# Turning the 32x32 inverses inside SBUF with two VectorE transposes, and fetching half of M earlier, in a hybrid decoder step

**Profiler page.** One profiled execution on the slowest core, in us unless ns is written; L12 is line 12 of the kernel. 1 busy time (PEld: TensorE's weight loads), 2 busy tenths in 40 slices (PEclk: granted clock), 3 DMA queues, 4 the chain that ended last, 5 costly groups with the idle time before them and its releaser, 6 DMA issues.

```text
span 714.1 us, 12312 instructions; the slowest of 8 cores (697.1 to 714.1 us)
## 1 busy us (share of the span) xinstructions
PE 632.7 (89%) x4249; PEld 581.2 (81%) x4249; DVE 389.0 (54%) x618; ACT 229.8 (32%) x499; POOL 120.5 (17%) x77
## 2 busy tenths in 40 slices
PE   1879896886989998988898999968889999999998
PEld 0478796676889987988888999835579999999998
DVE  0685499776554699962435233164645166666300
ACT  2534454442555604223433212123440122222100
POOL 0244132457453124130000001100000000000000
PEclk9999899797999999999999999969999888888889
DMA  7621031011112312489922224920006857787780
GB/s 188 170 60 31 29 102 32 0 61 63 60 60 72 107 64 59 130 236 261 339 78 88 89 89 151 297 91 1 0 1 197 271 178 244 246 251 248 229 266 34
DMA packets 49462, 92.39 MB, mean 129 GB/s; under 512 B 19773, under 2 KB 29549, under 8 KB 48890
## 3 DMA queue, kind: packets, MB, share of 16 engines
q1 hardware_dynamic: 43178, 86.09, 39.5%
q10 hardware_dynamic: 5904, 4.47, 1.9%
q0 software_dynamic: 320, 1.05, 0.4%
HBM read 81.71 MB, written 9.89 MB: 128 GB/s over the span
## 4 chain that ended last, share of the span: by engine, by line
PE 57%; DVE 20%; issue 8%; ACT 6%; DMA 4%; SPq 2%; POOL 1%; DVEq 0%; ACTq 0%; POOLq 0%
PE banks L268 30%; DVE px_acc L945 4%; PE banks L274 3%; PE banks L275 3%; PE banks L276 2%; DVE px_sq L951 2%; PE banks L1643 2%; DMA xT<-in_xT 2%; DVE px_term L1029 2%; PE banks L1314 1%; DVE hx L922 1%; DVE px_acc L943 1%; DMA inverses<-px_mblk 1%; PE banks L1270 1%; PE banks L618 1%
## 5 line engine op out<-in xcount | busy, mean ns | idle before, releaser
L274 PE MATMUL banks<-k_hH,px_hi 128*128 128x344 f32 x384 | 131.9, 344 | 0.9 <-POOL px_lo L664 0.9
L275 PE MATMUL banks<-k_hL,px_hi 128*128 128x344 f32 x384 | 124.9, 325 | 0.0
L276 PE MATMUL banks<-k_hH,px_lo 128*128 128x344 f32 x384 | 124.8, 325 | 0.0
L268 PE MATMUL banks<-ff_hf,ring 128*128 128x134 f32 x704 | 93.6, 304 | 2.3 <-DVE ff_hf L2016 2.3
L268 PEld LDWEIGHTS banks<-ff_hf,ring 128*128 128x128 f32 x704 | 93.4, 215 | 2.5 <-issue 2.5
L274 PEld LDWEIGHTS banks<-k_hH,px_hi 128*128 128x128 f32 x384 | 75.0, 195 | 3.8 <-issue 3.0
L275 PEld LDWEIGHTS banks<-k_hL,px_hi 128*128 128x128 f32 x384 | 74.5, 194 | 2.5 <-issue 1.8
L276 PEld LDWEIGHTS banks<-k_hH,px_lo 128*128 128x128 f32 x384 | 74.2, 193 | 0.0
L268 PE MATMUL banks<-k_hw,ring 128*128 128x134 f32 (+1 forms) x448 | 58.7, 289 | 2.4 <-ACT mr_rawq L1333 2.4
L664 POOL TENSOR_TENSOR px_lo<-k_raw_w,px_hi 128x1024 fp32r<-128x1024 f32 x16 | 46.2, 2886 | 80.6 <-ACT px_hi L748 80.4
L268 PEld LDWEIGHTS banks<-k_hw,ring 128*128 128x128 f32 x448 | 56.3, 199 | 2.9 <-issue 2.7
(11 more groups left out here) (328 smaller groups left out, 1012.4 us busy)
## 6 DMA issues: line engine op xcount, KB each, us to landing
ring<-in_w_win SPq DMA_DIRECT2D x88, 512.0 KB, 4.9
k_raw_w<-in_w_pre SPq DMA_DIRECT2D x17, 512.0 KB, 3.5
ring<-in_w_down SPq DMA_DIRECT2D x16, 512.0 KB, 4.6
xT<-in_xT SPq DMA_DIRECT2D x3, 1376.0 KB, 14.6
ring<-in_w_down SPq DMA_DIRECT2D x8, 384.0 KB, 4.0
keys<-px_kst SPq DMA_DIRECT2D x4, 516.0 KB, 2.7
at_kT<-keys SPq DMA_DIRECT2D x1, 2064.0 KB, 12.9
m_rows<-px_m ACTq DMA_DIRECT2D x8, 256.0 KB, 2.2
```

The lines of the kernel that those rows point to most:

```text
L268: ins = pe.matmul(out, k.ring[r][:, c * P:c * P + P], act(a), start=first and n == 0, stop=last and n == len(chunks) - 1)
L274: pe.matmul(out, w[0], a[0], start=start, stop=False)
L275: pe.matmul(out, w[0], a[1], start=False, stop=False)
L276: return pe.matmul(out, w[1], a[0], start=False, stop=stop)
```

**Starting point.**

| what | us |
|---|---|
| time, median of 3 runs | 714.25 (712.48 to 715.66) |
| the profiled execution: time | 715.64 |
| its span on the slowest core (core 1) | 714.1 |
| spans of the eight cores | 697.1 to 714.1 |
| TensorE busy on core 1 | 632.7 (89%) |
| VectorE, ScalarE, GpSimd busy | 389.0, 229.8, 120.5 |

**Task.**

```python
def gated_delta_chunked(q, k, v, beta, g, s0):        # c = 64 tokens a chunk
    ...
    kb = k * beta[..., None]
    m = jnp.where(strict, jnp.einsum('bhnid,bhnjd->bhnij', kb, k) * decay, 0.0)
    t_mat = lax.linalg.triangular_solve(eye + m, jnp.broadcast_to(eye, m.shape), left_side=True, lower=True)
    u = jnp.einsum('bhnij,bhnjv->bhniv', t_mat, vb)
    w = jnp.einsum('bhnij,bhnjd->bhnid', t_mat, kb * jnp.exp(gc)[..., None])
    ...                                                # a scan over the chunks

def trunk_layer(x, ...):
    h = rmsnorm(x, norm_mix)
    proj = h @ w_in                                    # all q, k, v and gates at once
    ...
    o_a, s_new = gated_delta_chunked(q_a, k_a, v_a, beta, g, s0)
    ...
    x = x + mixed @ w_o
    ...
    x = x + (jax.nn.silu(gate) * val) @ w_down
    return x, k_rows, v_b, s_new, conv_a_new, conv_f_new
```

**Modification.** The store of both layouts and the eight loads go. VectorE writes `packed[0]` and `packed[1]` straight from `inv` by two 32x32-block transposes (one reads `inv` with rows and columns swapped), in place of the copy into `mblk`. All who waited for the store or the loads now wait for one semaphore of these transposes. SyncE loads weight block 6 right behind it, then waits for the last projection and fetches the first half of M, and only then stores the last keys and loads weight blocks 7 and 8. The second half of M stays where it was in the order.

```diff
@@ sync, end of the first stage
-        sp.wait_ge(blk_ready, 1)
-        sp.dma_start(k.inv_dram[0], inv[:, :, :]).then_inc(blk_out, 16)
-        sp.wait_ge(blk_ready, 2)
-        sp.dma_start(k.inv_dram[1], mblk[:, :, :]).then_inc(blk_out, 16)
+        sp.wait_ge(turned, 1)
         load_window(k, sp, 6)
-        sp.wait_ge(blk_out, 32)
-        for n in range(2):
-            for b in range(P // BLK):
-                load_rows(n, b)
+        sp.wait_ge(slot_done[slot["vb3"][0]], slot["vb3"][1] + 1)
+        k.load_m(sp, 0)
         spill_keys(3)
         for i in range(RING_EARLY, RING_SOON):
             load_window(k, sp, i)
@@ scalar, last values
-                act.wait_ge(blk_out, 32)
+                act.wait_ge(*k.blocks_turned)
@@ vector, behind the last row of the inverse
-                    dve.sem_inc(blk_ready, 1)
-                    link(dve.tensor_copy(mblk[:, :, :], inv[:, :, :].rearrange("p j c -> p c j")))
-                    dve.sem_inc(blk_ready, 1)
+                    dve.transpose(k.packed[0][:, :, :].rearrange("p t j -> p j t"), inv[:, :, :].rearrange("p i j -> p j i"))
+                    dve.transpose(k.packed[1][:, :, :].rearrange("p t j -> p j t"), inv[:, :, :]).then_inc(turned, 1)
+                    dve.wait_ge(turned, 1)
@@ mixer, sync
-        sp.wait_ge(*k.pe_projected)
-        load_m(0)
         sp.wait_ge(*k.pe_transposed)
@@ mixer, scalar, own0
-                    act.wait_ge(k.packed_in[1], 16 * (P // BLK))
+                    act.wait_ge(*k.blocks_turned)
@@ mixer, vector
         link(dve.memset(L[:, :, :], 0.0))
-        dve.wait_ge(k.packed_in[0], 16 * (P // BLK))
```

More of the change, by code:

```diff
@@ L388, in prefix_stage @@
     (hi_ready, lo_ready, zeroed, ba_ready, chain, gate_act, g_ready, exps_done, conv_in, conv_done, silu_done, squared, inverted, normed,
-     gp_ready, negd_ready, esl_ready, m_done, vs_ready, m_in, blk_ready, blk_out, pchain) = (sem(n) for n in (
+     gp_ready, negd_ready, esl_ready, m_done, vs_ready, m_in, pchain) = (sem(n) for n in (
          "hi", "lo", "zeroed", "ba", "chain", "gate_act", "g", "exps", "conv_in", "conv", "silu", "squared", "inverted", "normed",
-         "gp", "negd", "esl", "m", "vs", "m_in", "blk", "blk_out", "pchain"))
+         "gp", "negd", "esl", "m", "vs", "m_in", "pchain"))
     sb = k.area("px", k.m_conv, M_END)
@@ L409, in prefix_stage @@
     k.packed = [k.put(f"packed{n}", [P, BLK, BLK], k.m_results + n * 4 * BLK * BLK) for n in range(2)]
-    k.packed_in = [sem(f"packed_in{n}") for n in range(2)]
+    turned = sem("turned")
     mblk = k.put("px_mblk", [P, BLK, BLK], k.m_conv)
@@ L497, in load_blocks @@
                     sp.dma_start(mblk[b * BLK:(b + 1) * BLK, :, :], src).then_inc(m_in, 16)
[L499 to L505, removed]
         spills = ("kb1", "vb2")
@@ L1041, in prefix_stage @@
     k.px_freed |= {2 * NB + u: (tp_free[u], sum(b == u for uses in tp_use.values() for b, _ in uses)) for u in range(2)}
-    k.term_free, k.inv_stored, k.bias_stored, k.small_made = (blk_ready, 1), (blk_out, 32), (bias_rows_out, 32), (small_done, 1)
+    k.blocks_turned, k.bias_stored, k.small_made = (turned, 1), (bias_rows_out, 32), (small_done, 1)
     k.m_stored = [(m_out[u], 16 * (PT // 2)) for u in range(2)]
@@ L1155, in rows_of, with load_m @@
         return (L, U)[n][r, :, :].rearrange("p t (h n) -> p (t h) n", h=H)[:, :, r], k.packed[n][r, :, :]
+    def load_m(sp, half):
+        a = slice(half * PT // 2, (half + 1) * PT // 2)
+        sp.dma_start(M[:, a, :], k.m_dram[:, a.start * H:a.stop * H, :].rearrange("p (t h) n -> p t (h n)", h=H)).then_inc(mt_in[half], 16)
+    k.load_m = load_m
     @block.sync
     def _(sp):
-        def load_m(half):
-            a = slice(half * PT // 2, (half + 1) * PT // 2)
-            sp.dma_start(M[:, a, :], k.m_dram[:, a.start * H:a.stop * H, :].rearrange("p (t h) n -> p t (h n)", h=H)).then_inc(mt_in[half], 16)
-        sp.wait_ge(*k.pe_projected)
-        load_m(0)
         sp.wait_ge(*k.pe_transposed)
@@ L1176, in _ @@
             if i == RING + 1:
-                load_m(1)
+                k.load_m(sp, 1)
                 sp.dma_start(Ss[:, :, :], d["state0"]).then_inc(state_in, 16)
@@ L2082, in layer @@
     dram = lambda name, shape: nc.dram_tensor(name, shape, F32, kind="Internal").ap()
-    k.bias_dram, k.m_dram, k.inv_dram = dram("bias_rows", (H, P, ML)), dram("m_rows", (P, PT * H, P)), dram("inverses", (2, P, BLK, BLK))
+    k.bias_dram, k.m_dram = dram("bias_rows", (H, P, ML)), dram("m_rows", (P, PT * H, P))
     k.k_dram, k.v_dram = dram("keys", (P, H, TP)), dram("values", (P, NT, W))
```

**Predicted.** The seam between first stage and mixer was taken as bound by the inverses' DRAM round trip. Its wait of 2.41 us and about 1.9 us of clock summed to 4.3 us gained: 710.2 us, range 707.0 to 713.5.

**Outcome.** The edit saved 0.54% of the run time.

| | before | after |
|---|---|---|
| median of 36 runs each, us | 714.43 | 711.15 |
| ratio after / before | | 0.9946, 95% interval 0.993 to 0.9963 |
| spans by core in the profile, us | 697.1 to 714.1 | 697.2 to 708.9 |
| granted clock, median core of die 0 / die 1 | 0.923 / 0.932 | 0.924 / 0.930 |

What follows compares the result with a forecast made beforehand.

Steps and rivals of the forecast that it cites:

- ScalarE no longer waits for the loads from DRAM, so TensorE no longer stands: Seam between first stage and mixer: TensorE's wait of 2.41 us before the fourth own projection would go.
- The clock term: Behind TensorE's wait at the seam: granted clock 0.56 should not fall if TensorE doesn't stop, gaining about 1.9 us.
- The sum: At the seam: 2.41 us of wait and about 1.9 us of clock give 4.3 us.
- the shift was carried through: Mixer behind the seam: a chain on TensorE that should carry the shift to the end, though clock may fall later.
- What it adds is off the path: VectorE before the mixer: two transposes replace a 1.13 us copy, some 1 to 4 us more, where VectorE idles anyway.
- M as no new wait: First product of M, now near 334.5 us: M, issued near 314.5 us, would not become the new wait.
- The other side, weight blocks late behind M: SyncE's queue: weight blocks 7 and 8 land late, TensorE waits over 2.41 us, time about 717 us; no separate chance.

**Why the prediction was right, with one term mis-sized.**

**The direction and the time were right.** Forecast were 710.2 us, 707.0 to 713.5, with faster likelier than the same. Measured were 711.15 us against 714.43 us, ratio 0.9946 (0.993 to 0.9963). That it is faster is clear; whether by over 0.5%, to which 0.53 was given, is not, as the interval reaches to both sides of it.

**The main cause: ScalarE no longer waits for the loads from DRAM, so TensorE no longer stands.** The mixer starts with eight projections of the core's own tokens. Behind the first of them ScalarE's first copy into U waited for the inverses to come back from DRAM, and its move of the second own projection out of its bank stood behind that copy. TensorE, with two banks in turn, needs that bank for the fourth projection and stood 2.1 to 4.3 us before it on all eight cores, 2.6 us in the mean. The prediction had 2.41 us, from the slowest core. After, that wait is gone, and the seam between the last projection of the first stage and the first product of M fell from 24.0 to 20.5 us, mean of eight cores. With only a pause of four copies put back on ScalarE in the kernel after, and no transfer, TensorE stood 3.3 us in the mean and the seam was 23.8 us. With the kernel before and only ScalarE's order changed, so that the copies stood behind the moves, it was 21.6 us with the whole round trip still running.

**The clock term was too large: forecast 1.9 us, measured 1.0 us net.** The step said that the block behind the stop runs at 0.56 of the clock and that, if TensorE doesn't stop, it should not fall. What the fall cost had nearly the right size. The five projections behind the stop took 11.09 us on the slowest core and 11.1 us in the mean, against 9.44 us on the one core whose clock stayed full, so 1.7 us. (The forecast set the 1.83 us of 16 matmuls against a stretch of 3.90 us that by its row holds 19; these lose 1.7 us, not 1.9 us.) Products put into the stop took them from 10.97 to 12.41 us on seven cores down to 9.35 to 9.44 us on all eight. The step that failed is that without the stop the clock would stay full. In the kernel after all eight cores ran at a granted clock of 0.81 for 4.8 to 15 us inside or just behind the same projections, and the same five took 10.2 us in the mean. Two cores of the kernel after (1 and 3) also show 0.50 at the start of the own projections, behind waits of 1.6 and 0.5 us at the end of the first stage, as three had before. At the full clock the eight projections take 15.3 us (core 7 before); the mean was 17.55 us before and 16.52 us after, so 2.2 us of loss became 1.2 us, not nothing. The Trainium skill, "TensorE: Matmul & The Clock Gate", section "What's actually happening", tells of a clock gate whose window runs free of the program; by that a stop of one length may or may not bring the half clock. The run with the pause on ScalarE agrees: three cores fell and five did not, behind stops of 3.1 to 3.5 us.

**The sum.** 2.6 us of wait and 1.0 us of clock make 3.6 us, where the seam shows 3.5 us and the prediction 4.3 us. The mixer behind it gave back 0.5 us in the mean (from 1.1 us gained to 1.9 us lost over the cores), and the last part 0.1 us, less than the profile of one execution can tell. The clock of 0.81 that cores 0 to 3 kept until 339 to 343 us is not shown to be the reason: these four lost 0.3 us in the mixer, the other four, back at the full clock by 333 us, 0.7 us. The ratio gives 3.9 us (2.6 to 5.0) at the end, so the shift was carried through, as forecast.

**What it adds is off the path: right.** The two transposes took 2.12 and 2.03 us against a copy of 1.13 us, 3.0 us more, inside the estimate of 1 to 4 us. VectorE was still idle for 3.0 us before the mixer's clearing of L, where it had been idle for 5.7 us.

**M as no new wait: right, but the earlier fetch brought nothing.** The prediction didn't claim a gain for it. With the transposes kept and M back at its old place in the order, the seam was 20.6 us against 20.5 us. The two means are made up of different stretches of lower clock, so the plainer sign is that M had landed 8.1 to 10.0 us before its first product on all cores: without the eight loads SyncE comes to M early anyhow, at 310 to 316 us. M's place matters only where the round trip stays. With ScalarE's order changed in the kernel before, TensorE stood for M for 0.4 to 1.8 us on seven cores, and with M moved forward there as well the seam was 22.0 us against 21.6 us: waits for a weight block (0.5 to 1.4 us on four cores) and longer ones for ScalarE took the place of the wait for M.

**The other side, weight blocks late behind M, did not come true in this change, but is real.** With the round trip's transfers put back ahead of M, TensorE stood 0.4 to 7.7 us for weight block 7, and the seam was 24.9 us. In the kernel after no core waits for a weight block there.

**What stays open.** Whether the stretch at 0.81 is the price of a TensorE that no longer stops. It stands in the profile after on all eight cores and not in the one before, but no profile of the six experiments, taken in two later sessions, shows it there, and one of these is of the kernel after with M late, in which TensorE runs as densely on five cores. The Trainium skill, same page, section "Seeing it yourself", names a third state of 13/16 of the clock, 81.2%, a current limit that takes a whole die. The trace agrees with the level, and all four cores of either die have it, for 15 us each on one and 4.8 to 6.3 us on the other; whether they enter and leave it together can't be read, as each core's times count from its own start. Nor was it tried what the traffic alone costs with SyncE left free. In the two runs on the kernel before with ScalarE's order changed the round trip was left in place, and the seam was 1.1 to 1.5 us longer than after; they ran in another session and without the clock of 0.81, so this is a rough figure.

**What to carry to other kernels.**

Look for an engine that serves a bank in strict order and has a wait for something else in front of that service: most of the cost can lie in the place of the wait and not in the transfer, and moving the wait two steps back regained 2.4 of 3.5 us here with no transfer removed. The rest, 1.1 us, came only with the round trip taken out, by slower operations on an engine with slack (4.15 us for 1.13 us), which also frees SyncE's queue for what stands behind it. Count a clock that comes back as a chance, not a sure term, when the stretch is a few microseconds long: of 1.9 us forecast, 1.0 us came.

**What the runs showed of the hardware that was not expected.**

- The half clock behind a stop of TensorE is not certain. Stops of 2.1 to 4.3 us brought it on seven of eight cores before, stops of 3.1 to 3.5 us on three of eight with the pause put on ScalarE. With the round trip's traffic put back, stops of 3.0 to 7.7 us for a weight block brought it on five cores, stops of 3.2, 2.5 and 0.4 us on the other three did not. Where it came, 80 matmuls took 10.9 to 12.4 us in place of 9.4 us.
- A granted clock of 0.81 made 16 matmuls take 2.20 us in place of 1.83 us, and all eight cores of the kernel after had it, for some 15 us on one die and 4.8 to 6.3 us on the other. In none of the profiles of the six experiments does a core have it in this stretch.
- Eight transfers of 128 KB in rows of 128 B from DRAM to DRAM held SyncE for 12.05 to 14.51 us over the eight cores, where the eight loads into SBUF took 7.48 to 10.08 us to issue; what stood behind them, not who read them, paid.
- VectorE's transposition of a 128x1024 tile in 32x32 blocks took 2.0 to 2.1 us, nearly twice a copy of the same size with its reads turned, 1.13 us. The Trainium skill, "VectorE: DVE Perf Modes", section "The three transpose paths", says that VectorE transposes in independent 32x32 blocks, which is just what this layout wants. The trace agrees so far as two such operations made both layouts in fp32, with no other step behind them.
